# Scan scratch, ring slots and layer boundary rearranged in a two-layer hybrid decoder step

### Which function is being tuned?

```python
D_MODEL, SEQ, DEPTH, DEC_BATCH, DEC_SEQ, PAST_LEN, PAGE_SIZE = 1024, 256, 2, 8, 8, 2048, 128
N_EXP_GROUPS, EXP_PER_GROUP, TOP_K, D_EXPERT = 4, 8, 2, 512

def token_mixing(h, pos, p, cache):
    (aq, ak, av, bq, bk, bv, b_lr, b_gate, cq, ck, cv, d_z, d_xbc, d_dt) = jnp.split(h @ p['w_in'], split_at, axis=-1)
    ...
    # A: dilated sliding-window attention over cached window + new keys
    branches = [dilated_gather_attn(aq, k_all, v_all, win_k.shape[1], dil, win // dil) for win, dil in A_PATTERNS]
    ...
    # B: gated linear attention, chunked scan from state_gla
    log_a = jax.nn.log_sigmoid((b_lr @ p['w_gla_a2'] + p['b_gla_a']).astype(jnp.float32)) / GLA_TAU
    o_b, gla_state = gla_chunked(heads(bq, B_HEADS) * (B_DK ** -0.5), heads(bk, B_HEADS), heads(bv, B_HEADS),
                                 heads(log_a, B_HEADS), s0_gla)
    ...
    # C: stick-breaking attention over the paged cache + new keys
    o_c = stick_breaking(cq, k_all, v_all, cache[2].shape[1], p['b_sb'])
    ...
    # D: causal depthwise convolution, then Mamba-2 SSD scan from state_ssm
    xbc, conv_state = causal_dwconv(d_xbc, conv_prev, p['w_conv'], p['b_conv'])
    dt = jax.nn.softplus((d_dt + p['dt_bias']).astype(jnp.float32))
    y, ssm_state = ssd_chunked(xs, dt, a, heads(bm, D_GROUPS), heads(cm, D_GROUPS), s0_ssm)
    ...
    mixed = jnp.concatenate([o_a, o_b, o_c, o_d.astype(o_a.dtype)], axis=-1) @ p['w_out']

def block(x, c, pos, p, cache):
    mod = (jax.nn.silu(c) @ p['w_ada'] + p['b_ada'])[:, None, :]
    shift1, scale1, gate1, shift2, scale2, gate2 = jnp.split(mod, 6, axis=-1)
    h = rmsnorm(x, p['g_norm1']) * (1.0 + scale1) + shift1
    mixed, new_state = token_mixing(h, pos, p, cache)
    x = x + gate1 * mixed
    h = rmsnorm(x, p['g_norm2']) * (1.0 + scale2) + shift2
    x = x + gate2 * hier_moe(h, p['w_router_grp'], p['b_router_grp'], p['w_router_exp'], p['b_router_exp'],
                             p['w_exp_gate'], p['w_exp_up'], p['w_exp_down'])   # top 1 of 4 groups, top 2 of 8 SwiGLU experts
    return x, new_state
```

### What does the change do?

- `SCAN_SLOT` 2 becomes 3: the ring scratch of the scans lies in slots 3 and 4. `SCR` goes from 10412 to 11776, and `gla.raw` and `gla.kdT` move, so that the scans use nothing of the first window buffer but the convolution's input. The third page list (slot 2) and the first window are put into the stream in mid-projection; the window waits for `pre_T`, the copy of the convolution's tail.
- The four conditioning loads ahead of layer 0's experts go to slots 3, 2, 5, 0 and are issued together; layer 0's experts take the slots in the order 4, 1, 3, 2, 5, 0. Three of the four conditioning products run before the router instead of two.
- The tails product (L667) puts alternate channel blocks into four groups of 32 columns and the router (L1073) into two of 64; the parts are added by the products with a folding matrix that turn them.
- At the end of a layer the eight output chunks get a PSUM bank each, VectorE treats the sample columns in two steps of four chunks, half of the last slot copy goes from ScalarE to VectorE, the row sums are eight accumulating products on TensorE in place of GpSimd's seven additions, and the two meetings go. The norm after the mixer leaves the last two squares to TensorE.
- The sample columns are scaled by channel (or by row in the first norm) while the row sums are still on the way.

The diff, without the declarations of semaphores, the constant table and the dense path that these inputs do not take:

```diff
@@ -48,9 +48,11 @@
 RING = 6
-SCAN_SLOT = 2
+SCAN_SLOT = 3
 HALF_SLOTS = (0, 1, 2, 3, 5)
 IN_SLOT = 5
+ADA_SLOTS = (3, 2, 5, 0)
+MOE_SLOTS = ((4, 1, 3, 2, 5, 0), (0, 1, 2, 3, 4, 5))
 PAGES = PAST // PAGE
...
@@ -197,14 +200,14 @@
         cT = v3(cT_, 0, KT8, 32)
-        wtail, wr = v3(par, WTAIL, 8, 36), v3(par, WR, 8, 36)
+        wtail = v3(par, WTAIL, 8, 32)
         qA, qC, kP = v3(qA_, 0, 2, T), v3(qC_, 0, 2, T), v3(kP_, 0, 4, SEQ)
...
         ident, ones = K("ident"), K("ones")
-        SCR, AUX = 10412, 4096 * SCAN_SLOT
+        SCR, AUX = 11776, 4096 * SCAN_SLOT
         PT = v3(big, 0, 20, T)
-        tailT = big[0:36, 6400:6720]
+        tailT = big[:, 6400:6720]
         squared = v3(big, 8960, KT8, T)
@@ -244,9 +247,9 @@
             la = rr[:, :]
-            qg, kg, kdT = PT[:, BQ, :], PT[:, BK, :], big[:, 16224:16544]
+            qg, kg, kdT = PT[:, BQ, :], PT[:, BK, :], big[:, 16652:16972]
             qgz = PT[:, CK:CK + 4, :]
-            raw = L3(8108, 8, 64)
+            raw = L3(3200, 8, 64)
             kdt = v3(slots, AUX + 7680, 3, 128)
@@ -269,16 +272,16 @@
             xw = L3(SCR, 3, 256)
-            bm = L3(11180, 8, 128)
-            st0 = L3(13228, 8, 128)
-            stp = L3(14252, 4, 128)
-            y = L3(12204, 2, T)
+            bm = L3(SCR + 768, 8, 128)
+            st0 = L3(SCR + 2816, 8, 128)
+            stp = L3(SCR + 3840, 4, 128)
+            y = L3(SCR + 1792, 2, T)
             gated = PT[:, Z:Z + 2, :]
-            sq = L3(11564, 2, T)
-            v, tt, u, w1, l, d, eq, dt, da, cum, w = (L3(14764 + 12 * i, 3, 4) for i in range(11))
-            alog = big[:, 14896:14900]
-            last = L3(14900, 12, 2)
-            dsk = big[:, 14924:14926]
+            sq = L3(SCR + 1152, 2, T)
+            v, tt, u, w1, l, d, eq, dt, da, cum, w = (L3(SCR + 4352 + 12 * i, 3, 4) for i in range(11))
+            alog = big[:, SCR + 4484:SCR + 4488]
+            last = L3(SCR + 4488, 12, 2)
+            dsk = big[:, SCR + 4512:SCR + 4514]
...
@@ -448,7 +455,7 @@
                   ("w_ada", 9), ("w_ada", 10), ("w_in", 3), ("w_ada", 11), ("w_in", 4), ("pages", 0), ("w_in", 5), ("pages", 1),
-                  *(("w_in", i) for i in range(6, 10)), ("window", 0), ("window", 1), ("w_in", 10), ("w_in", 11)]
+                  ("w_in", 6), ("pages", 2), ("window", 0), ("w_in", 7), ("w_in", 8), ("w_in", 9), ("window", 1), ("w_in", 10), ("w_in", 11)]
         order = []
@@ -459,13 +466,13 @@
                 elif kind == "pages":
-                    order.append(("pages", l, j, page_slot(0, j), sem["c_rows_mm"], DB * l + 1))
-            order += [("pages", l, 2 * b + x, page_slot(b, x), sem["c_rows_mm"], DB * l + b + 1) for b in range(1, DB) for x in range(2)]
+                    order.append(("pages", l, j, page_slot(0, j), sem["c_rows_mm"], DB * l + j // 2 + 1))
+            order += [("pages", l, j, page_slot(0, j), sem["c_rows_mm"], DB * l + j // 2 + 1) for j in range(3, 2 * DB)]
             order.append(("att", l, 0, 4, sem["unit_out_mm"], DB * l + DB))
...
             if l == 0:
-                order += [("w_ada", 1, j, slot, sem["mod_rows_mm"], 13 + j) for j, slot in enumerate((3, 5, 0, 4))]
-            order += [("moe", l, q, q % RING, used, 6 * NE * l + q // 2 * 4) for q in range(3 * NE)]
+                order += [("w_ada", 1, j, slot, sem["mod_rows_mm"], 13 + j) for j, slot in enumerate(ADA_SLOTS)]
+            order += [("moe", l, q, MOE_SLOTS[l][q % RING], used, 6 * NE * l + q // 2 * 4) for q in range(3 * NE)]
         ROUNDS = 3 * GE // RING
@@ -517,8 +524,8 @@
                     sp.wait_ge(*freed(n))
-                if b == 1:
-                    sp.wait_ge(*((sem["rotated"], l + 1) if x else (sem["states_landed"], l * STATES + STATES)))
+                if b == 1 and x:
+                    sp.wait_ge(sem["states_landed"], l * STATES + STATES)
                 if l or b:
@@ -541,8 +548,9 @@
                 if b == 0:
+                    sp.wait_ge(sem["pre_T"], l + 1)
+                elif b == 1:
                     sp.wait_ge(sem["gla_scores_masked"], l + 1)
-                elif b == 1:
                     sp.wait_ge(sem["scans_landed"], l * SCANS + SCANS)
@@ -572,10 +580,9 @@
                             sp.wait_ge(ids_full, 17)
-                            numbers = page_numbers(0)
-                        load_pages(l, 0, numbers, j)
-                numbers = page_numbers(1)
-                load_pages(l, 1, numbers, 0)
+                        if j % 2 == 0:
+                            numbers = page_numbers(j // 2)
+                        load_pages(l, j // 2, numbers, j % 2)
                 load_pages(l, 1, numbers, 1)
@@ -588,12 +595,10 @@
                 if l == 0:
-                    for j in range(3):
+                    for j in range(4):
                         load("w_ada", 1, j, w_ada[1, j])
...
                 sp.wait_ge(late_outputs, LATE_OUTS * (l + 1))
-                if l == 0:
-                    load("w_ada", 1, 3, w_ada[1, 3])
                 for it in range(GROUPS):
@@ -623,6 +628,22 @@
                 mm(PS[:, 1, 0:T], ones, squared[:, 0, :], start=True, stop=True).then_inc(sem["rms_mm"], 1)
+            def x_row_sums(l):
+                for k in range(KT8):
+                    pe.wait_ge(sem["sq"], squares_before(l + 1) + KT8 + k + 1)
+                    i = mm(PS[:, 1, 0:T], ones, squared[:, k, :], start=(k == 0), stop=(k == 7))
+                i.then_inc(sem["rms_mm"], 1)
+            def late_row_sums(n):
+                pe.wait_ge(sem["squares_summed"], n + 1)
+                mm(PS[:, 1, 0:T], ones, squared[:, 0, :], start=True, stop=False)
+                for k in (6, 7):
+                    pe.wait_ge(sem["sq"], squares_before(n) + k + 1)
+                    i = mm(PS[:, 1, 0:T], ones, squared[:, k, :], start=False, stop=(k == 7))
+                i.then_inc(sem["rms_mm"], 1)
@@ -663,11 +684,11 @@
                 for k in range(KT8):
+                    g = k % 4
                     pe.wait_ge(sem["h_done"], 2 * KT8 * l + k + 1)
-                    i = mm(PS[0:36, 4, 0:T], wtail[:, k, :], mT[:, k, :], start=(k == 0), stop=(k == 7))
+                    i = mm(PS[32 * g:32 * g + 32, 4, 0:T], wtail[:, k, :], mT[:, k, :], start=(k < 4), stop=(k >= 4))
                 i.then_inc(sem["tails_mm"], 1)
-                pe.wait_ge(sem["xp_done"], l + 1)
                 for c in range(24):
@@ -702,9 +723,9 @@
                         pe.wait_ge(sem["tails_kept"], l + 1)
-                        mm(PS[:, 7, 0:T], wa2[0:16, :], tailT[0:16], start=True, stop=True).then_inc(sem["tails_mm"], 1)
+                        mm(PS[:, 7, 0:T], wa2, tailT, start=True, stop=True).then_inc(sem["tails_mm"], 1)
                         for t, (t0, n) in enumerate(SPANS):
-                            i = nc.tensor.transpose(PS[0:n, 5, 4 * t:4 * t + 4], tailT[32:36, t0:t0 + n], ident[32:36, 32:36])
+                            i = mm(PS[0:n, 5, 4 * t:4 * t + 4], tailT[:, t0:t0 + n], K("fold")[:, 16:20], start=True, stop=True)
                         i.then_inc(sem["turned"], 1)
@@ -1059,22 +1080,23 @@
                     i.then_inc(sem["proj_mm"], 1)
-                row_sums(2 * l + 1)
+                late_row_sums(l + 1)
                 if l == 0:
...
                     keep_warm(4)
-                next_mods(2)
+                next_mods(3)
                 if l == 0:
-                    pe.wait_ge(sem["mod_rows_kept"], 14)
+                    pe.wait_ge(sem["mod_rows_kept"], 15)
                 pe.wait_ge(sem["sample_scaled"], 2 * l + 2)
...
                     pe.wait_ge(sem["h_done"], KT8 * (2 * l + 1) + k + 1)
-                    i = mm(PS[0:36, 2, 0:T], wr[:, k, :], mT[:, k, :], start=(k == 0), stop=(k == 7))
+                    g = k % 2
+                    i = mm(PS[64 * g:64 * g + 64, 2, 0:T], par[:, WR + 36 * k:WR + 36 * k + 64], mT[:, k, :], start=(k < 2), stop=(k >= 6))
                 i.then_inc(sem["router_mm"], 1)
...
                 for t, (t0, n) in enumerate(SPANS):
-                    i = tr(PS[0:n, 4, t * 36:(t + 1) * 36], moe.logT[0:36, t0:t0 + n])
+                    i = mm(PS[0:n, 4, t * 36:(t + 1) * 36], moe.logT[:, t0:t0 + n], K("two_parts"), start=True, stop=True)
                 i.then_inc(sem["logits_turned"], 1)
@@ -1084,7 +1106,7 @@
                         keep_warm(3 - t)
-                next_mods(2)
+                next_mods(1)
                 if l == 0:
@@ -1144,8 +1166,11 @@
-                pe.wait_ge(m["slot_out_copied"], 2 * G + 2)
                 for h in range(2):
+                    if h == 0:
+                        pe.wait_ge(m["slot_out_copied"], 2 * G + 2)
+                    else:
+                        pe.wait_ge(m["last_half"], G // GROUPS + 1)
                     mm(PS[:, 6 + h, :], moe.spread[:, 1, :], moe.outs[:, 1, h * 512:(h + 1) * 512], start=False, stop=True).then_inc(m["slot_sum_mm"], 1)
@@ -1155,6 +1180,14 @@
```

(118 more changed lines are left out.)

### What does the profiler show before the change?

One profiled execution on the slowest core, in us unless ns is written; L12 is line 12 of the kernel. 1 busy time (PEld: TensorE's weight loads), 2 busy tenths in 40 slices (PEclk: granted clock), 3 DMA queues, 4 the chain that ended last, 5 costly groups with the idle time before them and its releaser, 6 DMA issues.

```text
span 1734.8 us, 24035 instructions
## 1 busy us (share of the span) xinstructions
PE 1599.1 (92%) x9906; PEld 774.7 (45%) x9906; DVE 522.1 (30%) x1227; ACT 360.2 (21%) x709; POOL 49.1 (3%) x72
## 2 busy tenths in 40 slices
PE   4999898988999999999889998989999999999985
PEld 3776555553333333333247664555433333333321
DVE  1453766650001001010144547765300100100113
ACT  2121353321111111011032114532210111011101
POOL 2000100010000000000010000001000000000001
PEclk9999999999999999999999999999899999999998
DMA  9955799749999999999887369992699999999993
GB/s 391 419 186 208 277 366 386 288 169 420 421 421 420 422 422 421 421 422 421 367 331 291 112 250 349 383 373 94 260 422 421 421 422 421 421 422 422 419 422 134
DMA packets 113238, 609.56 MB, mean 351 GB/s; under 512 B 13026, under 2 KB 15203, under 8 KB 51939
## 3 DMA queue, kind: packets, MB, share of 16 engines
q1 hardware_dynamic: 110418, 595.77, 85.6%
q0 software_dynamic: 2704, 12.15, 1.7%
HBM read 602.06 MB, written 5.81 MB: 350 GB/s over the span
## 4 chain that ended last, share of the span: by engine, by line
PE 68%; DMA 18%; DVE 9%; ACT 2%; issue 2%; POOL 0%; SPq 0%; PEldq 0%; DVEq 0%; PEld 0%; POOLq 0%; ACTq 0%
PE PS L1178 27%; DMA ring<-in_w_gate 13%; PE PS L691 9%; PE PS L1120 3%; PE PS L1136 3%; DMA ring<-in_w_down 3%; PE PS L608 3%; PE PS L968 2%; PE PS L637 2%; PE PS L1059 2%; DVE big L1666 2%; PE PS L1157 2%; PE PS L1128 2%; PE PS L892 1%; PE PS L906 1%
## 5 line engine op out<-in xcount | busy, mean ns | idle before, releaser
L1178 PE MATMUL PS<-ring,big 128*64 128x512 f32 x3072 | 685.3, 597 | 39.7 <-DMA ring<-in_w_gate 22.4
L1178 PEld LDWEIGHTS PS<-ring,big 128*64 128x64 f32 x3072 | 219.9, 137 | 469.3 <-issue 467.0
L1322 ACT ACTIVATE big<-PS 128x1024 f32<-128x1024 f32 (+6 forms) x226 | 133.8, 615 | 768.9 <-PE PS L1178 358.1
L691 PE MATMUL PS<-mT,ring 128*128 128x320 f32 x768 | 218.2, 436 | 0.3 <-DMA ring<-in_w_in 0.3
L1666 DVE TENSOR_TENSOR big<-big,PS 128x320 f32<-128x320 f32 (+3 forms) x92 | 49.9, 548 | 413.5 <-PE PS L1178 360.8
L691 PEld LDWEIGHTS PS<-mT,ring 128*128 128x128 f32 x768 | 142.8, 191 | 58.4 <-issue 3.3
L2193 DVE COPY mT<-PS 128x512 f32<-128x512 f32 x16 | 11.1, 692 | 225.6 <-PE PS L1136 225.6
L608 PE MATMUL PS<-cst,big 128*128 128x128 f32 (+5 forms) x390 | 67.3, 286 | 1.6 <-ACT big L1322 1.0
L2327 POOL TENSOR_TENSOR big<-big 128x320 f32<-128x320 f32 x35 | 30.2, 862 | 1321.4 <-ACT big L1318 1320.0
L1318 ACT ACTIVATE big<-PS 128x512 f32<-128x512 f32 x32 | 19.1, 597 | 228.1 <-PE PS L1178 228.1
L608 PEld LDWEIGHTS PS<-cst,big 128*128 128x128 f32 (+5 forms) x390 | 42.8, 141 | 52.3 <-issue 46.2
(11 more groups left out here) (287 smaller groups left out, 1300.4 us busy)
## 6 DMA issues: line engine op xcount, KB each, us to landing
ring<-in_w_gate SPq DMA_DIRECT2D x128, 1024.0 KB, 20.9
ring<-in_w_up SPq DMA_DIRECT2D x128, 1024.0 KB, 23.0
ring<-in_w_down SPq DMA_DIRECT2D x128, 1024.0 KB, 20.9
ring<-in_pool_kv SPq DMA_DIRECT2D x256, 256.0 KB, 6.9
ring<-in_w_ada SPq DMA_DIRECT2D x48, 1024.0 KB, 15.4
big<-in_windows SPq DMA_DIRECT2D x16, 2432.0 KB, 12.4
ring<-in_w_in SPq DMA_DIRECT2D x24, 1024.0 KB, 5.8
big<-in_w_side SPq DMA_DIRECT2D x16, 256.0 KB, 13.0
```

The source lines that it names most:

```text
L691: i = mm(PS[:, c % 2, 0:T], in_block(j)[:, k, m * 128:(m + 1) * 128], mT[:, k, :], start=(k == 0), stop=(k == 7))
L1178: i = mm(PS[SLOTS * x:SLOTS * x + SLOTS, out_bank + half, :], stationary(k, x), w, start=(k == 0), stop=(k == steps - 1))
L1322: return nc.scalar.activation(out, in_, ACT.Copy)
```

### What were the times without the change?

| quantity | value |
| --- | --- |
| time, median of 3 runs | 1739.36 us (1738.3 to 1741.05) |
| the profiled execution's own time | 1736.55 us |
| its span | 1734.8 us |
| TensorE (PE) busy | 1599.1 us, 92% |
| VectorE (DVE) busy | 522.1 us, 30% |
| ScalarE (ACT) busy | 360.2 us, 21% |
| GpSimd (POOL) busy | 49.1 us, 3% |
| DMA queue q1, share of 16 engines | 85.6% |
| bytes moved, mean rate | 609.56 MB, 351 GB/s |
| chain that ended last | PE 68%, DMA 18%, DVE 9%, ACT 2%, issue 2% |

### What happened to the run time?

Run time went down by 0.9%.

The changed kernel took 1723.74 us (median of 4 runs, 1720.98 to 1726.4) against 1740.11 us of the kernel before (median of 4 runs): a ratio of 0.991, 95% interval 0.9894 to 0.9925. That is 16 us less; 31 us were forecast, and the time lies just above the range. The profiled executions span 1734.8 and 1719.2 us.

A forecast was written before the change was run, and what follows sets the result against it. Bound by the weight stream in expert stages, around them by TensorE and the short chains between stages. Terms 5 + 11 + 3 + 7 + 5 = 31 us gave 1708 us, range 1697 to 1722 us.

The forecast's parts named there:

- the start of layer 0's experts: Layer 0's expert stage: the new slot order lets the weight stream start with slots full, as in layer 1; 5 us.
- the end of the layers: Both layer ends: merged sample parts, eight separate banks and sums on TensorE save about 5.5 us each, 11 us.
- the router and the norms: Router in two groups, shorter GpSimd sum, earlier sample scaling: save 3 us in layer 0, 4 us in layer 1.
- the early loads of pages and window: Mid-projection loads use idle transfers and remove about 5 of 7.9 us that TensorE waits before the cached scores.
- the tails product: Tails product of 4.47 us in four column groups: saves 3 us in layer 1; in layer 0 loads hide it.
- The rival, priced at 1743 us: Two large loads before projection block 7 hold SyncE's queue; narrower products lower TensorE's clock; some 35 us; chance of slower 0.04.

### Why the prediction had the direction right and the size twice too large

The forecast was 1708 us, a gain of 31 us; the kernel took 1723.74 us, a gain of 16 us. Two parts make nearly all of the gain. With only the start of layer 0's experts put back (old slots, fourth conditioning load behind the output stores, two conditioning products before the router) the kernel took 1732.26 us, so that part is worth 8.5 us. With only the end of the layers put back it took 1730.43 us, so that part is worth 6.7 us. Together 15.2 of 16.4 us; the smaller gains of the router and the norms went against slower sequences. Against the forecast, the end of the layers gave 4.3 us less, the early loads of pages and window nothing in place of 5 us, the tails product 2 us less, the start of layer 0's experts 3.5 us more, and the attention stages, for which the forecast had no term, took longer by some 6.7 us in the traces (8.6 us, less the 1.8 us by which the first of them started earlier).

**Layer 0's experts: 5 us forecast, 8.5 us measured, and only in part explained.** The step said that SyncE's queue, which issues in order, held the first expert load back behind a conditioning product whose slot it needed, and that the new slot order frees it: 5 us. The transfers did start earlier: they moved 178 GB/s between 342 and 387 us before and 346 GB/s after. From the output product to the last slot sum layer 0 took 528.6 us before and 528.1 us with only this part undone, and 516.8 to 523.5 us in the five traces with the new slots (the changed kernel and four kernels made from it by other edits). With this part undone the expert products of layer 0 waited 21.3 us for transfers, in those five traces 16.9 to 17.6 us; that is some 4 of the 8.5 us. (The kernel before, which came to the experts later, waited 18.0 us.) The rest is not separated, and neither is what the third conditioning product ahead of the router is worth, which belongs to the same part.

The forecast had no term for what TensorE does just ahead of the experts. Before, the granted clock was 0.82 on average over these 16 us, the gather product, which collects the tokens of the experts, took 8.24 us in place of 5.93, and TensorE then stood 3.35 us before its first expert product (0.45 us after). The new slots do not settle either. In the traces of the four other kernels that have them the gather product took 7.42 to 8.32 us, and the wait was 0.37 to 2.37 us. Nor was it a wait for weights: before, the loads that the first expert product reads were issued from 379.7 to 381.0 us, and these are their times to landing:

```profile
DMA to landing us min/median/max: 4.9/8.0/13.1
```

So they had landed by 394.1 us, and the product started at 403.13 us. At this place TensorE's program reads a flag and branches into the expert code; whether that is the wait was not tested.

**The end of the layers: 11 us forecast, 6.7 us measured.** The step said that merged sample parts, eight separate PSUM banks and sums taken on TensorE save 5.5 us at each of the two ends. The removed steps were counted well: VectorE's loop over eight chunks and the 2.85 us of meeting and last sums go, 9.9 us together. The new ones on TensorE have no term in the forecast. Eight products that turn the slots back (L1190) take 4.57 us and eight products that add the squares (L636) 4.32 us, one behind the other, and both lie on the chain that ended last:

```profile
861.27 4.57 PE PS L1190 x16
865.84 4.32 PE PS L636 x16
```

Before, the turning products overlapped with VectorE's loop, and only the first of them was on the chain, with 0.82 us. GpSimd's seven additions ran from 875.9 to 882.5 us, most of that inside VectorE's loop, which ended at 880.7 us. A reduction moved to a faster engine is on the chain in full if all of it waits in that engine's order behind other work.

**The tails product and the router: 3 us forecast for the tails in layer 1, about 1 us measured.** The step took 3 us off the tails product of 4.47 us by placing it in four column groups. The product went to 3.42 us, the router from 4.48 to 3.47 us in two groups. TensorE's weight loads in the tails product of the changed kernel (start, us, what, and in brackets the idle time before and what ended it):

```profile
875.79 0.14 PEld L689 LDWEIGHTS PS<-mT,par 128*32 128x32 f32 x2 [0.20 <-ACT mT L1351]
876.20 0.14 PEld L689 LDWEIGHTS PS<-mT,par 128*32 128x32 f32 x2 [0.27 <-ACT mT L1351]
876.59 0.14 PEld L689 LDWEIGHTS PS<-mT,par 128*32 128x32 f32 x2 [0.26 <-ACT mT L1351]
```

They come every 0.40 us, each after ScalarE has written the next chunk of its input, and eight chunks make the 3.4 us. The Trainium skill, page "TensorE: Matmul & The Clock Gate", section "Why this matters for your kernels", says that small products placed in distinct column groups run concurrently. In the conditioning products, whose inputs lie ready, the trace agrees: 64 of them in four groups take 1.89 us together, where one takes 0.286 us in the mean. For the tails product that speed was beyond what the producer delivers. The rest of the path from the output product to the experts did as forecast in layer 1: 3.8 us less, against 4. In layer 0, where 3 us were forecast, the same stretch was 3.6 us shorter than before with the new slots undone (58.1 against 61.7 us).

**The early loads: 5 us forecast, nothing measured.** The step said that TensorE waits 7.9 us before the cached scores, and that pages and a window loaded in mid-projection remove 5 of them. The step failed because the row of that wait was read wrongly. Its line is not that of the cached scores but the product of the side weights (a slice of the output weights for the two scans), a load of 256 KB that stands in the queue behind a window of 2.4 MB. After the change the same waits were 9.9 us, and with only the early loads undone they were 10.0 us and the time 1723.1 us, the same as with them. With the side weights issued ahead of the window their median landing time fell from 13.4 to 8.3 us, the waits on their product were gone, and the kernel took 1714.06 us, 9.7 us less than the changed one; some 2 us of that come from a gather product that ran at the full granted clock ahead of layer 1's experts (5.93 against 8.26 us). Only then did the early loads count: undone in that kernel, the time was 1718.38 us, 3 to 4 us more, and the waits on the windows 6.9 in place of 4.9 us. An early load helps only what TensorE waits for, and here it waited for another one.

**The attention stages took longer, which no step foresaw.** Projections and attention of layer 1 took 5.7 us more in the trace of the changed kernel. Of that, 1.1 us is more waiting for the side weights in layer 1 (4.2 us before, 5.3 after). In two places the granted clock is low, where before it was 1.00 throughout (us, busy time of PE, PEld, DVE, ACT, POOL, then PEclk, DMA share, GB/s):

```profile
1145.00:1155.00 10.00, 8.19 (x55) 4.58 (x58) 5.00 (x9) 3.10 (x6) 0.00 (x0) 0.83 0.87 303
1045.00:1055.00 10.00, 9.38 (x98) 5.27 (x90) 5.79 (x14) 2.84 (x7) 0.00 (x0) 0.68 0.62 229
```

The products on the pages there took 3.38 us at 1048 us where they take 1.93 at full clock. The kernels with one part undone took 298.4 to 298.8 us for this stage, so some 3 us of the loss are in all of them and the rest of this trace alone. Each of them has a stretch of 12 us at 0.86 in it. Whether the change causes these stretches stays open: there is a single trace of the kernel before. They are not the early loads' doing, as the kernel without those has one too.

**The rival, priced at 1743 us,** had the two large loads hold up the projection's weights behind the scan's semaphore, and the narrower products leave TensorE at a lower granted clock. Neither shows: TensorE's wait for projection weights is 0.4 us over the whole span (0.3 before), and the granted clock is 1.00 over the 10 us behind the tails product of layer 1 and over the 12 us behind the router of layer 0.

### What carries over to other kernels?

Before a wait is priced, look up which load its line reads and what stands ahead of that load in its queue: a small load that is needed soon goes ahead of a large one that is needed later. Two loads in one in-order queue are also what held the experts back, and there a new order of slots, by which the first loads take places that are free already, was worth 8.5 us together with one load and one product moved, more than any other part. A clock or a wait in one trace is to be looked up in the traces of other kernels that share the code before it is put down to a change. Work that moves to another engine is to be counted in full where it is serial there, and narrower products gain only as much as their input arrives faster.

### What did the runs show of the hardware that I had not expected?

- A load of 256 KB issued after one of 2.4 MB on the same queue took 13.4 us to land in the median, up to 14.8 us; issued ahead of it, 8.3 us. The Trainium skill, page "DMA: Bandwidth & Descriptors", section "Two DMAs through the same engine are not ordered", says that within one queue of a DMA engine descriptors start in order; these landing times agree.
- TensorE's granted clock fell in the middle of a stage in which it was busy some 90% of the time: 0.68 on average over 1045 to 1055 us, after 10 us in which it had been busy 7.53 us. The kernel before had the same 7.53 of 10 us in the same place and stayed at 1.00.
- Before the first expert product of layer 0 TensorE stood idle with its weights landed: 0.37 to 0.63 us in the three traces in which its first weight loads then came every 0.43 us (full clock), and 1.90 to 3.41 us in the four in which they came every 0.85 us (half of it). The cause is open.
